# Side-input gate projection of a hybrid layer: prompt tiles by seven products per 512 columns, sample tile plain

## The edit

For the two prompt tiles a block's product (256 tokens x 2048 features x 512 columns) is computed as a 2x2 by 2x2 block product with seven products in place of eight: half tiles of features (8 matmuls of N = 256 each) against sums of weight blocks, formed on POOL (`column_sum`, four of 128x2048 per block), and sums of the activations, formed once on DVE (`row_sum`, four of 128x1024). ACT copies two of the products out of PSUM, and DVE adds the seven together (seven additions of 128x256 per block) ahead of the sigmoid. The sample tile keeps its two units of 16 matmuls per block: first in blocks 0 to 2, last in block 3. Tiles are combined and transposed in the order 2, 0, 1, and some buffers and load waits move with that.

```diff
+        TILES = (2, 0, 1)
+        PRODUCT_BANKS = (6, 7, 0, 1, 2, 3, 6)
+        ALONE, PAIRED = [(2, 0), (2, 1)], [(0, 1), (1, 1), (0, 0), (1, 0)]
...
-            sp.wait_ge(comb_done, COMB)
+            sp.wait_ge(q_sq, NT)
             sp.dma_start(gfin, a["g_final"].partition_broadcast(128)).then_inc(c_or_gain_in, 16)
             for i in range(2, 4):
                 for h in range(2):
-                    sp.wait_ge(ple_mm, PARTS + 6 * (i - 2) + 5 + h)
+                    sp.wait_ge(ple_mm, PARTS + 9 * (i - 1))
                     load_ple(i, h)
...
+            def column_sum(i, n, dst, p, q, consumed):
+                if i == 0:
+                    pool.wait_ge(ple_mm, PARTS)
+                    pool.wait_ge(comb_done, 4)
+                else:
+                    pool.wait_ge(ple_mm, PARTS + products_first(i - 1) + consumed + 1)
+                sub(dst, p, q, ALU.subtract).then_inc(ple_cols, 1)
+                pool.wait_ge(ple_cols, 4 * i + n + 1)
+
+            for i in range(4):
+                b11, b12, b21, b22 = ple_blocks(i)
...
+                column_sum(i, 0, t1_ple, b12, b11, 1)
+                column_sum(i, 1, t2_ple, b22, t1_ple, 2)
+                column_sum(i, 2, t3_ple, b22, b12, 4)
+                column_sum(i, 3, t4_ple, b21, t2_ple, 6)
...
+            dve.wait_ge(xp_evac, 4 * NT)
+            dve.wait_ge(comb_done, COMB)
+            row_sum(1, s1_ple, a21_ple, a22_ple, ALU.add)
+            row_sum(2, s2_ple, s1_ple, a11_ple, ALU.subtract)
+            row_sum(3, s4_ple, a12_ple, s2_ple, ALU.subtract)
+            row_sum(4, a21_ple, a11_ple, a21_ple, ALU.subtract)
             dve.wait_ge(q_sq, NT)
...
+                dve.wait_ge(ple_sig, PARTS + copies_at(i) + 2)
+                plus(part_u2, part_p1, bank(2), 2)
+                plus(part_u4, part_u2, part_p5)
+                plus(part_u4, part_u4, bank(3), 3)
+                plus(part_u3, part_u2, bank(4), 4)
+                plus(part_c22, part_u3, part_p5)
+                finish(i, 0, 1, part_u4)
+                finish(i, 1, 1, part_c22)
+                plus(part_p1, part_p1, bank(5), 5)
+                finish(i, 0, 0, part_p1)
+                plus(part_u3, part_u3, bank(6), 6)
+                finish(i, 1, 0, part_u3)
...
+            def ple_product(i, n, stationary, moving):
+                if n == 6:
+                    pe.wait_ge(ple_sig, PARTS + copies_at(i) + 1)
+                elif i and n == 1:
+                    pe.wait_ge(ple_sig, PARTS + copies_at(i - 1) + 2)
+                elif i:
+                    pe.wait_ge(ple_sum, 7 * (i - 1) + {0: 7, 2: 1, 3: 3, 4: 4, 5: 6}[n])
+                for k in range(HK):
+                    last = mm(banks[PRODUCT_BANKS[n]][:, 0:SLAB], stationary[:, k, :], moving[:, k, :], start=(k == 0), stop=(k == HK - 1))
+                last.then_inc(ple_mm, 1)
+
+            def paired(i):
+                b11, b12, b21, b22 = ple_blocks(i)
...
+                pe.wait_ge(xp_evac, 4 * NT)
+                ple_product(i, 0, a11_ple, b11)
+                pe.wait_ge(ple_rows, 4)
+                pe.wait_ge(ple_cols, 4 * i + 1)
+                ple_product(i, 1, s1_ple, t1_ple)
+                pe.wait_ge(ple_cols, 4 * i + 2)
+                ple_product(i, 2, s2_ple, t2_ple)
+                ple_product(i, 3, s4_ple, b22)
+                pe.wait_ge(ple_cols, 4 * i + 3)
+                ple_product(i, 4, a21_ple, t3_ple)
+                ple_product(i, 5, a12_ple, b21)
+                pe.wait_ge(ple_cols, 4 * i + 4)
+                ple_product(i, 6, a22_ple, t4_ple)
+
             tile_transposes(0)
...
+            alone(0, lambda h: tile_transposes(h + 1))
+            paired(0)
+            for i in (1, 2):
+                alone(i)
+                paired(i)
+            paired(3)
+            alone(3)
```

More of the change, by code:

```diff
@@ L245, in hybrid_stream_step @@
         pool_sums, dve_sums, part_out, part_read = sem("pool_sums"), sem("dve_sums"), sem("part_out"), sem("part_read")
-        quads_done, x3_ready, t_ready, mixch, gy_done = (sem("quads_done"), sem("x3_ready"), sem("t_ready"), sem("mixch"),
-                                                         sem("gy_done"))
+        quads_done, x3_ready, t_ready, gy_done = sem("quads_done"), sem("x3_ready"), sem("t_ready"), sem("gy_done")
         x_again, wo_mm, wo_done = sem("x_again"), sem("wo_mm"), sem("wo_done")
@@ L311, in hybrid_stream_step, with ple_blocks, ple_order, alone_first @@
         xsq = arena[:, RH + 2 * T:RH + 2 * T + D]
-        gfin = slot[5][:, 0:D]
+        gfin = arena[:, RH + 1024:RH + 1024 + D]
         yfin = [arena[:, keep.at + t * D:keep.at + (t + 1) * D] for t in range(NT)]
         ple_slab = [[slab[3], slab[4]], [slab[0], slab[1]]]
-        units = [(i, t, h) for i in range(4) for t in range(NT) for h in range(2)]
+        TILES = (2, 0, 1)
+        part_p1, part_p5, part_u2 = (arena[:, RH + 256 * n:RH + 256 * n + SLAB] for n in range(3))
+        part_u3, part_u4, part_c22 = (arena[:, RH + 4608 + 256 * n:RH + 4608 + 256 * n + SLAB] for n in range(3))
+        t1_ple, t2_ple = v3(slot[2][:, 0:HK * SLAB], HK), v3(slot[2][:, HK * SLAB:2 * HK * SLAB], HK)
+        t3_ple, t4_ple = v3(slot[5][:, 0:HK * SLAB], HK), v3(slot[5][:, HK * SLAB:2 * HK * SLAB], HK)
+        s1_ple, s2_ple = (v3(arena[:, convmem_at + 1024 * n:convmem_at + 1024 * n + 1024], HK) for n in range(2))
+        s4_ple = v3(arena[:, RH + 3072:RH + 4096], HK)
+        a11_ple, a12_ple, a21_ple, a22_ple = (xn2T[:, k * HK:(k + 1) * HK, t * 128:(t + 1) * 128] for t in range(2) for k in range(2))
+        def ple_blocks(i):
+            b1, b2 = ple_slab[i % 2]
+            return b1[:, 0:HK, :], b2[:, 0:HK, :], b1[:, HK:KC, :], b2[:, HK:KC, :]
+        PRODUCT_BANKS = (6, 7, 0, 1, 2, 3, 6)
+        ALONE, PAIRED = [(2, 0), (2, 1)], [(0, 1), (1, 1), (0, 0), (1, 0)]
+        def ple_order(i):
+            return ALONE + PAIRED if i < 3 else PAIRED + ALONE
+        units = [(i, t, h) for i in range(4) for t, h in ple_order(i)]
+        unit_at = {u: n for n, u in enumerate(units)}
+        def alone_first(i):
+            return 9 * i + (7 if i == 3 else 0)
+        def products_first(i):
+            return 9 * i + (0 if i == 3 else 2)
+        def sig_at(i, t, h):
+            u = unit_at[i, t, h]
+            return u + 2 * i + (2 if i == 3 or (t, h) in PAIRED else 0)
+        def copies_at(i):
+            return 8 * i + (0 if i == 3 else 2)
+        def first_last(t):
+            mine = [u for u in units if u[0] == 3 and u[1] == t]
+            return mine[0], mine[-1]
         ple_part = yfin
@@ L327, in hybrid_stream_step @@
         router_in, r_mm, r_lt, r_exp, r_step = sem("router_in"), sem("r_mm"), sem("r_lt"), sem("r_exp"), sem("r_step")
-        xT_tr, xT_evac, x_sq, x_ms, x_rt, x_rstd = (sem("xT_tr"), sem("xT_evac"), sem("x_sq"), sem("x_ms"), sem("x_rt"),
-                                                    sem("x_rstd"))
+        xT_tr, xT_evac, x_sq, x_ms, x_rt = sem("xT_tr"), sem("xT_evac"), sem("x_sq"), sem("x_ms"), sem("x_rt")
         lg_out, lg_tr, bf_ready = sem("lg_out"), sem("lg_tr"), sem("bf_ready")
@@ L337, in hybrid_stream_step @@
         yrow_out, yrow_free, rows_mm, rows_ready = sem("yrow_out"), sem("yrow_free"), sem("rows_mm"), sem("rows_ready")
-        dn_free, ple_step, f_rc = sem("dn_free"), sem("ple_step"), sem("f_rc")
+        dn_free, f_rc = sem("dn_free"), sem("f_rc")
         comb_in, comb_done = [sem(f"comb_in{n}") for n in range(2 * NT)], sem("comb_done")
@@ L341, in hybrid_stream_step @@
         ple_mm, ple_sig, ple_done = sem("ple_mm"), sem("ple_sig"), sem("ple_done")
+        ple_sum, ple_rows, ple_cols = sem("ple_sum"), sem("ple_rows"), sem("ple_cols")
         pslab = [sem(f"pslab{n}") for n in range(4)]
@@ L344, in hybrid_stream_step @@
                                                       sem("q_ok"))
-        f_sq, f_ms, f_rt, f_ok, f_chain = sem("f_sq"), sem("f_ms"), sem("f_rt"), sem("f_ok"), sem("f_chain")
+        f_sq, f_ms, f_rt, f_ok = sem("f_sq"), sem("f_ms"), sem("f_rt"), sem("f_ok")
         y_scaled, f_out = sem("y_scaled"), sem("f_out")
@@ L557, in _ @@
             sp.sem_inc(wait_stop, 1)
-            for t in range(NT):
+            for t in TILES:
                 for half in range(2):
@@ L563, in _ @@
             for h in range(2):
-                sp.wait_ge(comb_done, 4 * (h + 1))
+                sp.wait_ge(comb_done, 4 * (h + 2))
                 load_ple(1, h)
-            sp.wait_ge(comb_done, COMB)
+            sp.wait_ge(q_sq, NT)
             sp.dma_start(gfin, a["g_final"].partition_broadcast(128)).then_inc(c_or_gain_in, 16)
@@ L729, in _ @@
                         pool.sem_inc(yrow_free, 1)
+            def column_sum(i, n, dst, p, q, consumed):
[8 more added lines that the diff above has]
+                b11, b12, b21, b22 = ple_blocks(i)
+                for h in range(2):
+                    pool.wait_ge(pslab[2 * (i % 2) + h], 16 * (i // 2) + 16)
```

(125 more changed lines are left out.)

## What the kernel has to compute

```python
ple_gate = jax.nn.sigmoid(_rms_norm(x, lp['g_ple']) @ lp['w_ple_gate'])   # 2048 x 2048
x = x + ple_gate * (p.astype(x.dtype) @ lp['w_ple'])                      # 256 x 2048
...
y_prompt = _rms_norm(hp, g_final)
y_sample = _rms_norm(hs, g_final)
```

## Baseline

| what | value |
|---|---|
| median of 3 runs | 2820.34 us (2819.96 to 2821.4) |
| profiled execution, span | 2820.5 us (no separate time of this execution is at hand) |
| PE busy | 2709.6 us, 96% |
| PE weight loads (PEld) busy | 2124.0 us, 75% |
| DVE, ACT, POOL busy | 924.6, 406.6, 314.3 us |
| PE's share of the chain that ended last | 85% |

### One profiled run, no edit

How to read it: one execution, slowest core, us unless ns; L and a number is a source line. 1 busy time by engine, 2 the same in 40 slices (tenths; PEclk the granted TensorE clock), 3 DMA queues, 4 the chain that set the end, 5 groups by cost and what they waited for, 6 DMA issues and landing times.

```text
span 2820.5 us, 39275 instructions
## 1 busy us (share of the span) xinstructions
PE 2709.6 (96%) x16595; PEld 2124.0 (75%) x16595; DVE 924.6 (33%) x1735; ACT 406.6 (14%) x806; POOL 314.3 (11%) x200
## 2 busy tenths in 40 slices
PE   8999999999999999999999989999998999998998
PEld 5666565699999999999998866665555665555687
DVE  3444343456877444544430020111100110101312
ACT  2212120222222000000001120000000000000412
POOL 0010000245656000200010000000000000000000
PEclk9999999999999999999999999999999999999999
DMA  5654344333442333333346349999999999999631
GB/s 149 188 152 131 115 145 130 93 97 100 125 127 93 117 120 120 120 120 117 108 132 226 101 195 390 432 430 428 429 427 429 428 427 428 430 423 425 224 120 45
DMA packets 228202, 637.17 MB, mean 226 GB/s; under 512 B 10361, under 2 KB 199313, under 8 KB 208317
## 3 DMA queue, kind: packets, MB, share of 16 engines
q1 hardware_dynamic: 214226, 605.81, 56.4%
q0 software_dynamic: 10864, 27.57, 3.2%
q10 hardware_dynamic: 3014, 2.38, 0.3%
HBM read 616.18 MB, written 30.04 MB: 229 GB/s over the span
## 4 chain that ended last, share of the span: by engine, by line
PE 85%; DMA 10%; DVE 3%; issue 1%; ACT 1%; SPq 0%; DVEq 0%; POOL 0%; ACTq 0%; POOLq 0%
PE bank L1684 31%; PE bank L1582 14%; PE bank L1860 13%; DMA arena<-in_w_exp_up_dram 10%; PE bank L1823 6%; PE bank L1937 6%; PE bank L1778 6%; PE bank L1879 4%; PE bank L1648 0%; DVE arena L1168 0%; DVE arena L1385 0%; PE bank L1532 0%; PE bank L1737 0%; PE bank L1736 0%; DMA arena<-expert_rows 0%
## 5 line engine op out<-in xcount | busy, mean ns | idle before, releaser
L1684 PEld LDWEIGHTS bank<-arena 128*128 128x128 f32 x5376 | 875.9, 190 | 10.3 <-issue 5.8
L1684 PE MATMUL bank<-arena 128*128 128x192 f32 x5376 | 878.5, 326 | 4.5 <-issue 3.7
L1860 PE MATMUL bank<-arena 128*64 128x256 f32 x4096 | 464.2, 387 | 55.3 <-DMA arena<-in_w_exp_up_dram 36.5
L1860 PEld LDWEIGHTS bank<-arena 128*64 128x64 f32 x4096 | 302.8, 140 | 217.4 <-DMA arena<-in_w_exp_up_dram 43.3
L1582 PE MATMUL bank<-arena 128*128 128x384 f32 x1248 | 408.1, 489 | 1.1 <-DVE arena L1160 1.1
L1582 PEld LDWEIGHTS bank<-arena 128*128 128x128 f32 x1248 | 237.9, 191 | 168.9 <-issue 3.7
L1879 PE MATMUL bank<-arena 128*64 128x512 f32 x1024 | 226.8, 595 | 11.6 <-DVE arena L1426 11.6
L655 POOL TENSOR_TENSOR arena<-arena 128x1024 f32<-128x1024 f32 x72 | 191.4, 2659 | 153.9 <-DMA arena<-in_w_in_dram 140.2
L1823 PEld LDWEIGHTS bank<-arena 128*128 128x128 f32 x1536 | 176.5, 193 | 20.0 <-issue 20.0
L1823 PE MATMUL bank<-arena 128*128 128x128 f32 x1536 | 183.6, 278 | 1.6 <-DVEq L1403 1.6
L1420 DVE TENSOR_TENSOR arena<-arena,bank 128x256 f32<-128x256 f32 x32 | 13.5, 421 | 520.8 <-PE bank L1860 520.8
(11 more groups left out here) (341 smaller groups left out, 1672.6 us busy)
## 6 DMA issues: line engine op xcount, KB each, us to landing
arena<-in_w_exp_up_dram SPq DMA_DIRECT2D x32, 4096.0 KB, 19.5
arena<-in_w_exp_down_dram SPq DMA_DIRECT2D x32, 4096.0 KB, 18.8
arena<-in_w_in_dram SPq DMA_DIRECT2D x48, 2048.0 KB, 8.3
arena<-in_w_exp_gate_dram SPq DMA_DIRECT2D x16, 4096.0 KB, 27.9
arena<-in_w_exp_gate_dram SPq DMA_DIRECT2D x32, 2048.0 KB, 23.7
arena<-in_w_out_m_dram SPq DMA_DIRECT2D x8, 2048.0 KB, 8.3
arena<-in_w_out_r_dram SPq DMA_DIRECT2D x8, 2048.0 KB, 8.5
arena<-in_w_o_dram SPq DMA_DIRECT2D x8, 2048.0 KB, 9.4
```

Of the source, the lines that this page charges most:

```text
L1684: last = mm(bank, stationary[:, k, :], moving[:, k, :], start=(k == 0), stop=(k == HK - 1))
L1860: last = mm(banks[2 * x + i][h * SLOTS:(h + 1) * SLOTS, 0:FF // 2], xe[:, k, x * SLOTS:(x + 1) * SLOTS], wk[:, h * (FF // 2):(h + 1) * (FF ...
```

## On the chip

The kernel needs nearly the same time, 0.36% more.

The change makes the kernel slower, by 0.36%. The median went from 2821.32 us (2819.96 to 2822.09, 6 runs) to 2831.61 us (2825.3 to 2832.2, 6 runs), a ratio of 1.0036 with a 95% interval of 1.0024 to 1.0047. The profiled execution after the change took 2831.71 us, with a span of 2829.9 us.

The account below looks back on a forecast made before the run. The prediction took TensorE to bound this stage: -13.8 us for fewer records, +5.8 at start-up and +0.5 ahead of block 3 gave -7.5, so 2812.8 us, range 2809.5 to 2817.0.

Parts of the forecast that it names:

- The saving: Last stage on TensorE: 64 of 768 records fall away over four blocks, 13.8 us, all on the path that sets the end.
- TensorE waits 3 us for ACT's evacuation of the last tile: Start-up: product 0 needs the last tile at once, so TensorE stands about 3 us until ACT's copies end.
- it waits 1.6 us for DVE's sums of the activations: Start-up: four DVE sums take 4.9 us against product 0's 3.4; TensorE waits 1.6 us more or runs slow.
- Product 0 of block 3 waits 0.5 us: Right behind block 2's last product, it waits for the addition that empties its bank, an estimated 0.5 us.
- The step that failed: POOL's four sums per block have about 37 us and should stay hidden; the forecast's sum adds no cost for them.
- The forecast's way to a slower kernel: POOL's and DVE's sums slow each other: four activation sums at 3.73 us, start-up 10 us longer, end near 2823; slower 0.08.

## Review

### Why the prediction was wrong

It forecast 2812.8 us, a gain of 7.5 us; the kernel got slower, from 2821.32 to 2831.61 us. The main cause is POOL's weight sums: while one of them runs (4.5 us), an operation of DVE with two operands in SBUF does not get on, and TensorE waits for DVE in two places. With all of the sums left out, and plain weight blocks in their stead, the changed kernel took 2813.93 us: 17.7 us less, and 6.2 us less than the kernel before took beside it. So the rest of the forecast's sum was about right.

- The saving: 64 of the gate projection's 768 matmul records fall away, at 0.216 us each 13.8 us. Right: blocks of 112 records ran in 24.17 us, which is 0.216 us each, where nothing stopped them.
- TensorE waits 3 us for ACT's evacuation of the last tile, and behind that it waits 1.6 us for DVE's sums of the activations (4.9 - 3.4 is 1.5) or runs slow; 5 to 6.5 us in all. Right by itself: 3.1 us of wait and 26.10 - 24.17 = 1.9 us more in block 0; and 4.9 us in the kernel without POOL's sums, where the wait for the activation sums was 1.3 us. But the start cost 13.7 us, since the 5.3 us of waits at the transposes, 1.3 us of slow transposes and 2.0 us in the second unit came on top. With the four sums of block 0 alone left out the waits at the transposes were gone and the time was 8.2 us lower, 2823.41 us.
- Product 0 of block 3 waits 0.5 us for the addition that empties its bank. It waited 7.4 us, with 2.0 us of slow matmuls behind. The estimate was right for a chain of DVE at its own speed: 0.6 us, once POOL's third and fourth sum for block 3, which lie in that stretch, were moved behind it, and the time fell by 9.6 us to 2822.0 us.
- The step that failed: POOL's sums "have a whole block of about 37 us for four and should stay hidden", so the forecast's sum has nothing for them. They were in time (a block of 176 records is 38 us), and no wait of TensorE is put down to them. What was left out is what they do to DVE while they run: two operations that combine a tile took 10.87 us in place of 2.48, and an addition up to 4.62 us in place of 0.42, in DVE's work that TensorE needed at once.
- The forecast's way to a slower kernel named the right pair, POOL and DVE, but only for the four sums of activations, each of which ran undisturbed in 1.22 to 1.23 us. The cost fell on the combining of the tiles and on the end of block 2.

The trace of the kernel before had the sign. Of a group of 30 like DVE subtractions, two took 3.73 and 3.52 us where the others took 1.23, and the timelines of DVE and of POOL put both inside runs of POOL's sums; no other run of them overlaps the time of the 30:

```profile
905.52 3.73 DVE L1277 TENSOR_TENSOR arena<-arena 128x1024 f32<-128x1024 f32 x1 [6.91 <-DMA arena<-in_w_out_m_dram]
...
1177.44 3.52 DVE L1277 TENSOR_TENSOR arena<-arena 128x1024 f32<-128x1024 f32 x1 [4.37 <-DMA arena<-in_w_in_dram]
```

```profile
897.70 14.85 POOL L643 TENSOR_TENSOR arena<-arena 128x1536 f32<-128x1536 f32 x4
...
1169.42 14.84 POOL L643 TENSOR_TENSOR arena<-arena 128x1536 f32<-128x1536 f32 x4 [256.87 <-PE bank L1684]
```

The prediction saw the longest of them as what one subtraction had shown, and took it for a remote chance (0.08 for a slower kernel). It was the price of both meetings in that group. The Trainium skill, "SBUF — State Buffer", section "SBUF: two separate sides", says that DVE and GpSimd share a pair of ports under an exclusive lock: a DVE operation with two SBUF inputs and a GpSimd operation that reads SBUF exclude each other for a whole instruction. The traces here agree: an addition of 128x256 took 0.42 us with a PSUM operand beside a running sum, and up to 4.62 us with two SBUF operands.

### What to carry to other kernels

When work goes to an idle POOL, price it by what DVE must do in the same stretch, not by POOL's own deadline: list DVE's operations with two SBUF operands that TensorE will wait for, and add up to one POOL instruction for each that may meet one. If the sums are needed, start them where DVE's chain has slack (two moved sums gave 9.6 us here), or cut them into shorter instructions (9.3 us). Neither alone made this change pay: the times were 1.0005 and 1.0012 of the kernel before, and both together were not run. In the profile of before, look for the longest instance in a group, and for what the other engines did at that moment.

### What the runs showed of the hardware

POOL takes longer in its turn: its sum of 128x2048 took 4.5 us alone and up to 6.1 us among DVE's operations, and its piece of 128x512 took 1.26 to 3.0 us.

A wait of TensorE can cost more than its length. Views of three stretches after the change: just before the wait ahead of block 3, behind it, and a little later (length, busy time, records, granted clock, DMA share, GB/s):

```profile
2766.00:2773.00 7.00, 7.00 (x33) 1.00 0.00 0
...
2780.50:2783.00 2.50, 2.49 (x6) 0.50 0.03 7
...
2786.00:2790.00 4.00, 4.00 (x20) 1.00 0.00 0
```

The granted clock fell from 1.00 to 0.50, that is from 2.4 to 1.2 GHz, after TensorE had stood for 7.4 us, and the block behind it took 26.18 us where 24.17 is usual. The wait of 0.6 us, in the kernel with two of POOL's sums moved, left the block at 24.41 us.

The length of the wait alone does not settle whether the clock falls. Behind the wait of 3.1 us ahead of block 0 the clock was 0.50 to 0.56 in the changed kernel and in the one without block 0's sums, and 1.00 in the one without any sums and in the one with sums in pieces. Ahead of the first unit TensorE waits 2.7 to 2.8 us in each of these kernels; the unit took 8.83 us in the changed kernel, at a mean clock of 0.80, and 7.14 us in the kernel without any sums, at 1.00. What decides is not shown.
